# Moving the position-bias work of a two-layer decoder kernel: its loads and matmuls to the head of the queues, its stores to another DMA queue, and one semaphore for three weight loads

## The chip, the cores and the metric

The kernel runs on one core of one Trainium2 chip. The metric is the device time in microseconds (us) of one execution; lower is better. Everything is float32.

## The reference, cut to what matters

The program computes a decoder trunk of two layers on `x` (512 tokens, width 1024). Layer A is an RWKV7 time mix and a mixture of 32 experts; then keys and values are projected once from the residual stream; layer B is attention of three branches (compressed, selected, window) with a shared relative-position bias, and a second mixture of experts.

```python
h = h + rwkv7_time_mix(rms_norm(h, a_ln), ...)      # layer A
h = h + hier_moe(h, ...)
shared = nsa_shared_kv(h, kv_ln, kv_w, ...)          # six key/value parts, one projection
h = h + nsa_attention(rms_norm(h, b_ln), ..., rel_bias, *shared)
h = h + hier_moe(h, ...)
return rms_norm(h, final_ln)
```

Inside the time mix, six token-shifted mixes of the normed input feed projections: three small two-step ones for decay, `a` and gate (width 64, 64, 160), and three full 1024x1024 ones for k, v and r:

```python
xr, xw, xk, xv, xa, xg = (x + xx * mu[i] for i in range(6))
r, k, v = xr @ w_r, xk @ w_k, xv @ w_v
w = -softplus(-(w0 + tanh(xw @ w1) @ w2)) - 0.5
a = sigmoid(a0 + (xa @ a1) @ a2);  g = sigmoid(xg @ g1) @ g2
```

The bias is a table of 32 buckets by 16 heads, looked up by distance: `table[:, :, rel_bucket(tq[:, None] - pos)]`. It depends on nothing but `rel_bias`, so it can be made at any time before layer B.

## The kernel before, in words

Five engines run programs of their own, written out by hand, and meet only at semaphores. TensorE (PE) is `block.tensor`, ScalarE (ACT) `block.scalar`, VectorE (DVE) `block.vector`, GpSimd (POOL) `block.gpsimd`, SyncE (SP) `block.sync`. On each engine the order of the code is the order of the work: an instruction that waits holds all that stand behind it. SP issues nearly all DMAs; ACT issues some on a queue of its own. `arena` is one SBUF tensor cut into twelve regions of 4096 columns that many tiles share one after the other. Semaphores are reused: `GOES_ON` maps a later name onto an earlier one with an offset, so `kv_w_in` is the semaphore `lora2_in` from 64 on.

**The head.** SP issues `x`, `const`, `vec`, the first weights of the small projections (`w1l`, `a1l`, `g1l`, semaphore `lora1_in`), the three bias inputs (`fwd`, `rel`, `rev`, semaphore `bias_in`), the second weights (`lora2_in`), four row blocks of `a_wk`, and two stores of zeros into `y_rows` (L313). ACT squares and sums the four row blocks of `x` (L525), takes the root; DVE scales (L799); PE transposes the 4x8 blocks into the eight PSUM banks (`norm_transpose`, L1301; bank k holds column block k). ACT evacuates the even banks into `xT` (L553), DVE the odd ones (L822). DVE then makes the differences `xxT` (L834) and the mixes (L843, eight slots).

**The bias.** When all of `xT` is evacuated, PE makes the bias rows with four products of 33 contracted rows by 16 output rows into banks 4 to 7 (L1293 is the line of the helper `mm` that all products have). ACT copies them to `cmp_rows` and `rev_rows` (L562 to L564) and signals `rev_ev`. Much later, after the evacuations of the small projections, ACT issues two stores: `cmp_rows` to `cmp_dram`, and `rev_rows`, each row repeated 128 times, to `rev_dram` (L588, L589).

**The projections.** PE makes the first step of the small projections (banks 0 to 3), the second step (banks 4 to 7, 24 results), then for k and v eight row blocks each: block q is read from `wring[:, q % 4]`, a ring of four slots of 512 KB that SP fills (L322), and is multiplied with the mix of the same number into all eight banks. q runs from 0 to 7 for k, 8 to 15 for v, 16 to 23 for r. SP refills a slot when its use four blocks earlier is over:

```python
if q == 12:
    sp.wait_ge(sem("tr_done"), 8)
    sp.dma_start(head_of, ...).then_inc(sem("bias_in"), 16)
if q >= 20: ...
elif q >= 4:
    sp.wait_ge(sem("mix_used"), 24 + q - 3)
sp.dma_start(wring[:, q % 4, :], rows[k, :, :]).then_inc(sem(f"wring{q % 4}"), 16)
```

ACT evacuates k into region 8, waits for the `cmp_bias` store, and squares into region 6 (L601), where `cmp_rows` lies; it waits for `rev_out` before it evacuates v into region 9, where `rev_rows` lies. Then come the r projection, the scan over 64 packs, the output projection and the experts.

**Keys and values.** After the first experts POOL gathers their rows back in eight indirect DMAs (L501), DVE combines them (L1132), and the norm and its transposes follow (L1308, L695 to L697 on ACT, L1149 to L1151 on DVE). After the last gather SP issues the three parts of `kv_w`, 2 MB each (L372): the first on `kv_w0_in`, the others on `kv_w_in`. PE makes twelve results `kv(u)`: u 0 to 3 read part 0, u 4 to 7 part 1, u 8 to 11 part 2. Between `kv(3)` and `kv(4)` stand the eight query products, the gates and the compression MLP.

Of the kernel before, what the change touches and what calls it, by code (L numbers as in the profile page):

```python
# [10 lines left out]
P = 128  # L11
# [3 lines left out]
NK = D // P  # L15
# [60 lines left out]
def spread(ap, axis, n):  # L76

    ap = ap.unsqueeze(axis)
    return ap.broadcast_to([*ap.shape[:axis], n, *ap.shape[axis + 1:]])


def decoder_program(nc, d, out):
    stack = ExitStack()
    with stack:
# [5 lines left out]
        def sem(name):  # L90

            name = GOES_ON.get(name, (name, 0))[0]
            if name not in sems:
                sems[name] = stack.enter_context(nc.semaphore(name))
            return sems[name]

        def at(name, count):

            return count + GOES_ON.get(name, (name, 0))[1]
# [17 lines left out]
        def v8(name):  # L117
            at, n = VEC_AT[name]
            return vec[:, at:at + n]
# [6 lines left out]
        xT = region(1).rearrange("p (k t) -> p k t", k=NK)  # L126
# [6 lines left out]
        xn = region(5).rearrange("p (j c) -> p j c", j=NJ)  # L133
# [111 lines left out]
        w_kv = [region(i).rearrange("p (k n) -> p k n", k=NK) for i in (7, 8, 9)]  # L245
# [10 lines left out]
        fwd, rev = region(7)[0:33, 0:1024], region(7)[0:33, 1024:1664]  # L256
        rel = region(7)[0:33, 1664:1680]
        rev_rows = region(9)[0:NH, 3072:3712]
        cmp_rows = region(6)[0:NH, 2304:3328]
# [20 lines left out]
        rev_dram = nc.dram_tensor("rev_bias", (NH, P, 640), FP32, kind="Internal").ap()  # L280
        cmp_dram = nc.dram_tensor("cmp_bias", (NH, 1024), FP32, kind="Internal").ap()
# [9 lines left out]
        def _(sp):  # L291
            sp.dma_start(h, d["x"].rearrange("(j p) c -> p j c", p=P)).then_inc(sem("x_in"), 16)
            sp.dma_start(const[:, :], d["consts"]).then_inc(sem("const_in"), 16)
            sp.dma_start(vec[:, :], d["vecs"]).then_inc(sem("vec_in"), 16)
            sp.dma_start(w1l, d["a_w1"].rearrange("p (k n) -> p k n", k=NK)).then_inc(sem("lora1_in"), 16)
            sp.dma_start(a1l, d["a_a1"].rearrange("p (k n) -> p k n", k=NK)).then_inc(sem("lora1_in"), 16)
            sp.dma_start(g1l, d["a_g1"].rearrange("p (k n) -> p k n", k=NK)).then_inc(sem("lora1_in"), 16)
            sp.dma_start(fwd, d["bucket_fwd"]).then_inc(sem("bias_in"), 16)
            sp.dma_start(rel[0:32, :], d["rel_bias"]).then_inc(sem("bias_in"), 16)
            sp.dma_start(rev, d["bucket_rev"]).then_inc(sem("bias_in"), 16)  # L300
            sp.dma_start(w2l[0:64, :], d["a_w2"]).then_inc(sem("lora2_in"), 16)
            sp.dma_start(a2l[0:64, :], d["a_a2"]).then_inc(sem("lora2_in"), 16)
            sp.dma_start(g2l[:, :], d["a_g2"][0:128, :]).then_inc(sem("lora2_in"), 16)
# [2 lines left out]
            for i, w in enumerate(("a_wk", "a_wv", "a_wr")):  # L306
                rows = d[w].rearrange("(k p) n -> k p n", k=NK) if i < 2 else d[w]
                for k in range(NK):
                    q = 8 * i + k
                    if q == 4:  # L310
                        sp.wait_ge(sem("zero_rows"), 1)
                        for l in range(2):
                            sp.dma_start(y_rows[l][E * CAP:SLOTS, :].rearrange("(p q) c -> p q c", p=OVER * 8),  # L313
                                         spread(zero_rows[0:OVER * 8, :], 1, CAP // 8)).then_inc(sem("y_clear"), 16)
                    if q == 12:
                        sp.wait_ge(sem("tr_done"), 8)
                        sp.dma_start(head_of, d["head_of"].rearrange("h (m n) -> h m n", m=NP)).then_inc(sem("bias_in"), 16)
                    if q >= 20:
                        sp.wait_ge(sem("proj_mm"), q - 3)
# [3 lines that stand above are left out]
# [46 lines left out]
            overflow_sp(0)  # L369
            sp.wait_ge(sem("y_got7"), 16)  # L370
            for i in range(3):
                sp.dma_start(w_kv[i], d["kv_w"][i].rearrange("p (k n) -> p k n", k=NK)).then_inc(sem("kv_w_in" if i else "kv_w0_in"), 16)  # L372
            sp.dma_start(cmp_w2[0], d["cmp_k_w2x2"].rearrange("(s p) n -> p s n", p=P)).then_inc(sem("cmp_w2_in"), 16)
            sp.dma_start(cmp_w2[1], d["cmp_v_w2"].rearrange("(s p) n -> p s n", p=P)).then_inc(sem("cmp_w2_in"), 16)
            for i in range(2):
# [147 lines left out]
        def _(act):  # L523
# [25 lines left out]
            def norm_evacuate(i, dst, gain):  # L549

                for k in range(0, NK, 2):
                    act.wait_ge(sem("tr_done"), 8 * i + k + 1)
                    nc.scalar.activation(dst[:, k, :], bank[k][:, :], ACT.Copy,  # L553
                                         scale=gain[:, k:k + 1]).then_inc(sem("xT_act"), 1)

            act.wait_ge(sem("x_in"), 16)
            norm_squares(0, xn)
            act.wait_ge(sem("vec_in"), 16)
            norm_evacuate(0, xT, v8("a_ln"))
            act.wait_ge(sem("bias_mm"), 1)  # L560
            for i in range(2):
                nc.scalar.activation(cmp_rows[:, 512 * i:512 * i + 512], bank[4 + i][0:NH, :], ACT.Copy)  # L562
            nc.scalar.activation(rev_rows[:, 0:512], bank[6][0:NH, :], ACT.Copy, scale=-1.0)
            nc.scalar.activation(rev_rows[:, 512:640], bank[7][0:NH, 0:128], ACT.Copy, scale=-1.0).then_inc(sem("rev_ev"), 1)  # L564

            act.wait_ge(sem("lora_hid"), 1)
            nc.scalar.activation(hid_w[0:64, :], bank[0][0:64, :], ACT.Tanh).then_inc(sem("hid_ev"), 1)
# [15 lines left out]
                nc.scalar.activation(g_T[:, m, :], bank[4 + (3 * m + 2) % 4][:, :],  # L583
                                     ACT.Copy).then_inc(sem("lora_ev"), 1)

            act.wait_ge(sem("rev_ev"), 1)
            act.wait_ge(sem("y_clear"), 32)
            act.dma_start(cmp_dram, cmp_rows).then_inc(sem("cmp_bias"), 16)  # L588
            act.dma_start(rev_dram, spread(rev_rows, 1, P)).then_inc(sem("rev_out"), 16)  # L589
            for i, dst in enumerate((k_T, v_T)):  # L590
                for m in range(NP):
                    act.wait_ge(sem("proj_mm"), 8 * i + m + 1)
# [32 lines left out]
            for tick in range(PACKS + 11):  # L625
# [4 lines left out]
                for off, name, src, dst in (  # L630
# [8 lines left out]
                    n = tick - off  # L639
# [651 lines left out]
        def _(pe):  # L1291
            def mm(dst, lhsT, rhs, start=True, stop=True):
                return nc.tensor.matmul(dst, lhsT, rhs, start=start, stop=stop)  # L1293

            def norm_transpose(i, xn):

                for k in range(NK):
                    for j in range(NJ):
                        if k == 0:
                            pe.wait_ge(sem("xn_ready"), 4 * i + j + 1)  # L1300
                        last = nc.tensor.transpose(bank[k][:, P * j:P * j + P], xn[:, j, P * k:P * k + P], ident)  # L1301
                    last.then_inc(sem("tr_done"), 1)
# [6 lines left out]
                        if j == NJ - 1:  # L1309
                            last.then_inc(sem("tr_done"), 1)  # L1310

            pe.wait_ge(sem("const_in"), 16)
            norm_transpose(0, xn)

            pe.wait_ge(sem("xT_act"), 4)
            pe.wait_ge(sem("xT_dve"), 4)
            pe.wait_ge(sem("bias_in"), 48)
            pe.wait_ge(sem("rel_mask"), 1)
            for i in range(2):
                mm(bank[4 + i][0:NH, :], rel, fwd[:, 512 * i:512 * i + 512])  # L1320
            mm(bank[6][0:NH, :], rel, rev[:, 0:512])
            mm(bank[7][0:NH, 0:128], rel, rev[:, 512:640]).then_inc(sem("bias_mm"), 1)
            pe.wait_ge(sem("lora1_in"), 48)
            for i, parts in enumerate((((bank[0], w1l, 0, 64),), ((bank[1], a1l, 0, 64),),
                                       ((bank[2], g1l, 0, 128), (bank[3], g1l, 128, 160)))):
                for k in range(NK):
                    q = 8 * i + k
                    pe.wait_ge(sem("mix_ready"), q + 1)
                    for b, w, lo, hi in parts:
                        last = mm(b[0:hi - lo, :], w[:, k, lo:hi], mix[:, q % 8, :], k == 0, k == NK - 1)  # L1330
                    last.then_inc(sem("mix_used"), 1)
                pe.wait_ge(sem("mix_used"), 8 * i + 8)
                pe.sem_inc(sem("lora_hid"), 1)
            pe.wait_ge(sem("lora2_in"), 64)
            pe.wait_ge(sem("rev_ev"), 1)
            for m in range(NP):
                cols = slice(P * m, P * m + P)
                for i in range(3):
# [321 lines left out]
            pe.wait_ge(sem("xT_dve"), 9)  # L1660

            def kv(u):
                pe.wait_ge(sem("kv_w0_in"), 16)
                if u == 4:
                    pe.wait_ge(sem("kv_w_in"), at("kv_w_in", 32))
                if u >= 3:
                    evacuated = "kv_act" if u % 2 else "kv_dve"
                    pe.wait_ge(sem(evacuated), at(evacuated, (u - 3) // 2 + 1))
                b = bank[u % 3]
                if u < 8:  # L1670
                    col = 256 * (u // 2 % 2) + P * (u % 2)
                    for k in range(NK):
                        last = mm(b[:, :], w_kv[u // 4][:, k, col:col + P], xT_kv[:, k, :], k == 0, k == NK - 1)
                else:
                    j = u - 8
                    for v in range(2):
                        for k in range(NK):
                            last = mm(b[:, 256 * v:256 * v + 256], xT_kv[:, k, P * j:P * j + P],
                                      w_kv[2][:, k, 256 * v:256 * v + 256], k == 0, k == NK - 1)
                last.then_inc(sem("kv_mm"), 1)  # L1680
# [248 lines left out]
```

## Time and profile before

| | |
|---|---|
| Time, median of 3 runs | 2292.47 us (2291.64 to 2292.89) |
| Time of the profiled execution | 2291.64 us |
| Its span in the profile | 2289.8 us |
| PE busy | 2108.6 us, 92% |
| DVE, ACT, POOL busy | 732.4, 483.5, 282.9 us |
| Mean granted clock of TensorE | 0.967 of full speed |

The profile is of one execution. The span leaves out 1.8 us around it. Busy time of PE overlaps weight loads (PEld). "Idle before" is the time an engine had nothing to run just before an instruction, with what ended it. A DMA's time to landing runs from its issue until its semaphore is full, so it holds the time in which the transfer stood behind others. PEclk is the clock that TensorE was granted: 1.00 is 2.4 GHz, 0.50 is 1.2 GHz. DMA share is the mean busy share of the 16 DMA engines; in short stretches it can read a little over 1.

### The profile page before, as it was taken

Reading aid. Unit: us, or ns where it says so; the run is one execution under the profiler, and the core shown is the slowest. Engines: PE = TensorE matmul, PEld = TensorE weight load, DVE = VectorE, ACT = ScalarE, POOL = GpSimd, SP = SyncE. Lnnn points to the kernel's source line nnn. Section 1 sums busy time; section 2 is a strip of 40 time slices with the busy share of each in tenths; the row PEclk is TensorE's granted clock in tenths of the full one; section 3 lists DMA queues with packets and bytes.
Section 4 is the critical chain, followed back from the end, with each engine's and each line's share of the span. In section 5 each row is a group of like instructions: output and inputs, shape, how many; then the busy total and the mean of one; then the engine's idle time right before and its main releaser. Section 6 shows DMA issues by size and latency. Waiting matters only on the chain.

```text
span 2289.8 us, 30661 instructions
## 1 busy us (share of the span) xinstructions
PE 2108.6 (92%) x11820; PEld 1261.8 (55%) x11820; DVE 732.4 (32%) x1860; ACT 483.5 (21%) x1206; POOL 282.9 (12%) x569
## 2 busy tenths in 40 slices
PE   6999999999998799999999599999997999999994
PEld 2343389999983644444444246666646444444441
DVE  4212655555558321111111240346513211111113
ACT  2212244444431100000000110156611000000001
POOL 0000365555530000000000100001100000000001
PEclk9999999999999799999999799999997999999997
DMA  9371000000012679999999461100025799999994
GB/s 267 42 152 64 28 1 2 2 2 1 2 38 98 275 298 416 428 427 430 428 425 430 156 232 54 74 19 23 17 110 220 315 425 430 425 429 430 426 423 156
DMA packets 54453, 493.57 MB, mean 216 GB/s; under 512 B 8740, under 2 KB 13348, under 8 KB 37414
## 3 DMA queue, kind: packets, MB, share of 16 engines
q1 hardware_dynamic: 39670, 461.10, 49.2%
q10 hardware_dynamic: 12336, 22.09, 4.0%
q0 software_dynamic: 2304, 8.39, 1.0%
q8 instruction: 100, 1.64, 0.3%
q14 instruction: 43, 0.35, 0.0%
HBM read 458.46 MB, written 32.05 MB: 214 GB/s over the span
## 4 chain that ended last, share of the span: by engine, by line
PE 89%; DVE 5%; issue 2%; ACT 2%; DMA 1%; POOL 1%; ACTq 0%; DVEq 0%; POOLq 0%
PE bank L1293 85%; PE bank L1800 2%; DVE arena L1096 1%; PE bank L1522 1%; PE bank L1600 1%; DVE arena L1253 1%; PE bank L1301 1%; POOL arena L501 1%; DMA arena<-y_rows,ints 0%; DVE arena L799 0%; DMA arena<-x 0%; PE bank L1465 0%; ACT arena L525 0%; ACT arena L774 0%; DVE arena L1264 0%
## 5 line engine op out<-in xcount | busy, mean ns | idle before, releaser
L1293 PE MATMUL bank<-arena 128*128 128x128 f32 (+8 forms) x10232 | 1933.1, 417 | 69.4 <-DVE arena L1096 44.4
L1293 PEld LDWEIGHTS bank<-arena 128*128 128x128 f32 (+4 forms) x10232 | 1106.0, 173 | 831.3 <-issue 732.8
L643 ACT ACTIVATE arena<-bank 128x256 f32<-128x256 f32 (+3 forms) x512 | 176.6, 351 | 216.5 <-PE bank L1293 158.3
L671 ACT ACTIVATE arena<-bank 128x512 f32<-128x512 f32 x64 | 38.2, 597 | 823.2 <-PE bank L1293 823.2
L501 POOL DMA_INDIRECT arena<-y_rows,ints x16 | 17.9, 1116 | 1218.7 <-DMA y_rows<-arena 1214.5
L432 POOL TENSOR_TENSOR arena<-arena,const 128x128 f32<-128x128 f32 x384 | 147.9, 414 | 111.0 <-PE bank L1293 88.5
L1034 DVE TENSOR_TENSOR arena<-bank,vec 128x512 f32<-128x512 f32 x64 | 44.2, 691 | 346.3 <-PE bank L1293 346.3
L1088 DVE TENSOR_TENSOR arena<-arena,bank 128x256 f32<-128x256 f32 x64 | 26.9, 421 | 339.2 <-ACT arena L667 339.2
L930 DVE TENSOR_TENSOR arena<-bank,arena 128x128 f32<-128x128 f32 x256 | 70.4, 291 | 57.8 <-PE bank L1293 57.4
L774 ACT ACTIVATE arena<-arena,small 128x128 f32<-128x128 f32 (+3 forms) x128 | 70.4, 552 | 25.1 <-DVE small L1253 25.1
L1096 DVE COPY arena<-bank 128x256 f32<-128x256 f32 x64 | 26.9, 420 | 144.7 <-PE bank L1600 144.7
L843 DVE SCALAR_TENSOR_TENSOR arena<-arena,vec 128x512 f32<-128x512 f32 x48 | 34.4, 748 | 102.9 <-PE bank L1293 101.8
L1253 DVE CUSTOM_DVE_ANT_0 arena<-bank,arena 128x128 f32<-128x128 f32 (+3 forms) x128 | 57.4, 486 | 30.9 <-PE bank L1293 30.9
L1800 PE MATMUL bank<-const,arena 128*128 128x128 f32 x320 | 48.5, 282 | 10.4 <-DVE arena L1264 10.4
L1800 PEld LDWEIGHTS bank<-const,arena 128*128 128x128 f32 x320 | 33.8, 141 | 39.1 <-issue 26.3
L1293 PE MATMUL bank<-arena,const 128*128 128x512 f32 (+5 forms) x96 | 38.5, 546 | 16.6 <-DVE arena L1015 12.2
L525 ACT ACTIVATE arena<-arena 128x1024 f32<-128x1024 f32 x20 | 21.1, 1054 | 153.8 <-DVE arena L982 59.5
L667 ACT ACTIVATE arena<-bank 128x256 f32<-128x256 f32 x64 | 24.6, 384 | 120.2 <-issue 80.6
L517 POOL TENSOR_TENSOR arena<-arena 128x512 f32<-128x512 f32 x16 | 20.3, 1271 | 233.4 <-DVE arena L1280 233.4
L1293 PE MATMUL bank<-state,arena 128*128 128x128 f32 (+1 forms) x256 | 47.1, 315 | 2.1 <-DVE arena L822 1.9
L440 POOL TENSOR_TENSOR arena<-arena 128x512 f32<-128x512 f32 x8 | 12.6, 1571 | 249.3 <-DVE arena L888 249.3
L1301 PE MATMUL bank<-const,arena 128*128 128x128 f32 x96 | 19.2, 366 | 25.8 <-DVE arena L799 25.6
(198 smaller groups left out, 1077.4 us busy)
## 6 DMA issues: line engine op xcount, KB each, us to landing
arena<-m_w SPq DMA_DIRECT2D x64, 4096.0 KB, 21.0
arena<-m_w SPq DMA_DIRECT2D x64, 2048.0 KB, 13.6
y_rows<-arena ACTq DMA_DIRECT2D x128, 128.0 KB, 9.4
y_rows<-arena SPq DMA_DIRECT2D x2, 3840.0 KB, 41.8
arena<-kv_w SPq DMA_DIRECT2D x3, 2048.0 KB, 12.4
rev_bias<-arena ACTq DMA_DIRECT2D x1, 5120.0 KB, 55.6
arena<-a_wk SPq DMA_DIRECT2D x8, 512.0 KB, 16.1
arena<-a_wv SPq DMA_DIRECT2D x8, 512.0 KB, 3.4
```

What stands on the lines that cost most here:

```text
L432: nc_op = nc.gpsimd.tensor_tensor(dst.rearrange("p (a t) -> p a t", a=2), spread(src[:, m, c * C:c * C + C], 1, 2), mask, ALU.mult)
L501: nc.gpsimd.indirect_dma_start(out=y_got[:, q, :], out_offset=None, in_=y_rows[l], in_offset=bass.IndirectOffsetOnAxis(ap=slot_i[:, j, c:c ...
L643: nc.scalar.activation(dst(n), src, ACT.Copy).then_inc(sem("ev_" + name), 1)
L671: nc.scalar.activation(yb[:, n % 2, :], bank[6 + n % 2][:, :], ACT.Copy).then_inc(sem("yb_ready"), 1)
L774: last = nc.scalar.activation(probs[:, n % 3, a, 0:P * (j + 1)], probs[:, n % 3, a, 0:P * (j + 1)], ACT.Exp, scale=-1.0, bias=low[:, n % 3 ...
L930: nc.vector.tensor_tensor(dst(n), src, add(n), ALU.add).then_inc(sem("ev_x" + name), 1)
L1034: nc.vector.tensor_tensor(xgT[:, p % 2, 4 * q:4 * q + 4, :], bank[2 + q][:, :].rearrange("p (k t) -> p k t", k=4), spread(v8(f"m_ln{l}")[: ...
L1096: nc.vector.tensor_copy(hT[:, n % 2, :, :, :], bank[n % 2][:, 0:256].rearrange("p (i q t) -> p i q t", i=2, q=2)).then_inc(sem("h_ready"), 1)
L1253: last = nc.vector.tensor_tensor_reduce(out=probs[:, n % 3, a, 0:P * (j + 1)], in0=bank[2 * (n % 2) + a][:, 0:P * (j + 1)], in1=bias_h[:, ...
L1293: return nc.tensor.matmul(dst, lhsT, rhs, start=start, stop=stop)
L1301: last = nc.tensor.transpose(bank[k][:, P * j:P * j + P], xn[:, j, P * k:P * k + P], ident)
L1800: last = nc.tensor.transpose(bank[4 + a][:, P * s:P * s + P], probs[:, n % 3, a, P * s:P * s + P], ident)
```

## The change

Four edits of order and one of a semaphore:

1. SP issues the three bias inputs right behind `const`, ahead of `vec` and the `lora1` weights.
2. PE makes the bias products first, ahead of the transposes; ACT copies them out ahead of its evacuations of `xT`. PE waits for `rev_ev` before column block 4 of the transposes, since banks 4 to 7 are shared, and no longer ahead of the second step of the small projections. The wait for `lora1_in` stands ahead of those for `xT`.
3. The stores to `cmp_dram` and `rev_dram` are issued by SP at q = 12, behind a wait for `rev_ev`, and no longer by ACT. ACT's wait for `y_clear` there is gone.
4. All three parts of `kv_w` count on `kv_w_in`, and every `kv(u)` waits for all three.

```diff
@@ block.sync
             sp.dma_start(const[:, :], d["consts"]).then_inc(sem("const_in"), 16)
+            sp.dma_start(fwd, d["bucket_fwd"]).then_inc(sem("bias_in"), 16)
+            sp.dma_start(rel[0:32, :], d["rel_bias"]).then_inc(sem("bias_in"), 16)
+            sp.dma_start(rev, d["bucket_rev"]).then_inc(sem("bias_in"), 16)
             sp.dma_start(vec[:, :], d["vecs"]).then_inc(sem("vec_in"), 16)
...
             sp.dma_start(g1l, d["a_g1"].rearrange("p (k n) -> p k n", k=NK)).then_inc(sem("lora1_in"), 16)
-            sp.dma_start(fwd, d["bucket_fwd"]).then_inc(sem("bias_in"), 16)
-            sp.dma_start(rel[0:32, :], d["rel_bias"]).then_inc(sem("bias_in"), 16)
-            sp.dma_start(rev, d["bucket_rev"]).then_inc(sem("bias_in"), 16)
...
                     if q == 12:
+                        sp.wait_ge(sem("rev_ev"), 1)
+                        sp.dma_start(cmp_dram, cmp_rows).then_inc(sem("cmp_bias"), 16)
+                        sp.dma_start(rev_dram, spread(rev_rows, 1, P)).then_inc(sem("rev_out"), 16)
                         sp.wait_ge(sem("tr_done"), 8)
...
-                sp.dma_start(w_kv[i], ...).then_inc(sem("kv_w_in" if i else "kv_w0_in"), 16)
+                sp.dma_start(w_kv[i], ...).then_inc(sem("kv_w_in"), 16)
@@ block.scalar
             norm_squares(0, xn)
-            act.wait_ge(sem("vec_in"), 16)
-            norm_evacuate(0, xT, v8("a_ln"))
             act.wait_ge(sem("bias_mm"), 1)
...
             nc.scalar.activation(rev_rows[:, 512:640], bank[7][0:NH, 0:128], ACT.Copy, scale=-1.0).then_inc(sem("rev_ev"), 1)
+            act.wait_ge(sem("vec_in"), 16)
+            norm_evacuate(0, xT, v8("a_ln"))
...
-            act.wait_ge(sem("rev_ev"), 1)
-            act.wait_ge(sem("y_clear"), 32)
-            act.dma_start(cmp_dram, cmp_rows).then_inc(sem("cmp_bias"), 16)
-            act.dma_start(rev_dram, spread(rev_rows, 1, P)).then_inc(sem("rev_out"), 16)
@@ block.tensor
                 for k in range(NK):
+                    if i == 0 and k == 4:
+                        pe.wait_ge(sem("rev_ev"), 1)
...
-            pe.wait_ge(sem("const_in"), 16)
-            norm_transpose(0, xn)
-
-            pe.wait_ge(sem("xT_act"), 4)
-            pe.wait_ge(sem("xT_dve"), 4)
             pe.wait_ge(sem("bias_in"), 48)
             pe.wait_ge(sem("rel_mask"), 1)
...
             mm(bank[7][0:NH, 0:128], rel, rev[:, 512:640]).then_inc(sem("bias_mm"), 1)
+            pe.wait_ge(sem("const_in"), 16)
+            norm_transpose(0, xn)
+
             pe.wait_ge(sem("lora1_in"), 48)
+            pe.wait_ge(sem("xT_act"), 4)
+            pe.wait_ge(sem("xT_dve"), 4)
...
             pe.wait_ge(sem("lora2_in"), 64)
-            pe.wait_ge(sem("rev_ev"), 1)
...
             def kv(u):
-                pe.wait_ge(sem("kv_w0_in"), 16)
-                if u == 4:
-                    pe.wait_ge(sem("kv_w_in"), at("kv_w_in", 32))
+                pe.wait_ge(sem("kv_w_in"), at("kv_w_in", 48))
```

## Rows read from the trace of the kernel before

**Rows 1.** The page: GB/s of the DMAs in 40 equal slices.
```profile
GB/s 267 42 152 64 28 1 2 2 2 1 2 38 98 275 298 416 428 427 430 428 425 430 156 232 54 74 19 23 17 110 220 315 425 430 425 429 430 426 423 156
```

**Rows 2.** Chain that ended last, 0 to 140 us: start, duration, what.
```profile
17.48 4.70 PE bank L1301 x29
...
23.06 4.42 DVE arena L834
...
28.50 9.72 PE bank L1293 x16
...
95.02 45.12 PE bank L1293 x104
```

**Rows 3.** Timeline, 17 to 28 us: start, duration, instruction.
```profile
21.77 0.69 ACT L553 ACTIVATE arena<-bank,vec 128x512 f32<-128x512 f32 x1 [0.18 <-PE bank L1301]
23.06 2.95 PE L1293 MATMUL bank<-arena 33*16 33x512 f32 x8 [0.89 <-ACT arena L553]
26.04 1.06 ACT L562 ACTIVATE arena<-bank 16x512 f32<-16x512 f32 x2 [3.59 <-PE bank L1293]
27.49 0.25 ACT L564 ACTIVATE arena<-bank 16x128 f32<-16x128 f32 x1
```

**Rows 4.** Stretches, PE alone: length, busy, PEclk, DMA share, GB/s.
```profile
18.00:20.00 2.00, 2.00 (x11) 1.00 1.03 264
20.00:22.00 2.00, 2.00 (x19) 1.00 1.00 317
27.00:28.00 1.00, 0.00 (x0) 0.51 1.01 348
33.00:34.00 1.00, 1.00 (x2) 0.57 0.92 279
98.00:101.00 3.00, 3.00 (x8) 1.00 0.95 103
1323.00:1324.00 1.00, 1.00 (x3) 0.50 1.04 442
```

**Rows 5.** DMAs of the head: issues in the timeline; KB, us to landing.
```profile
1.22 0.49 SPq L293 DMA_DIRECT2D const<-consts  x1
5.07 0.58 SPq L301 DMA_DIRECT2D arena<-a_w  x1
const<-consts SPq DMA_DIRECT2D x1, 971.0 KB, 9.9
vec<-vecs SPq DMA_DIRECT2D x1, 72.0 KB, 9.5
arena<-a_w SPq DMA_DIRECT2D x1, 256.0 KB, 12.4
```

**Rows 6.** The same two views, 94 to 180 us.
```profile
150.47 0.33 SPq L322 DMA_DIRECT2D arena<-a_wv  x1
157.90 0.34 SPq L322 DMA_DIRECT2D arena<-a_wv  x1
178.50 0.33 SPq L322 DMA_DIRECT2D arena<-a_wv  x1
arena<-a_wv SPq DMA_DIRECT2D x1, 512.0 KB, 3.4
rev_bias<-arena ACTq DMA_DIRECT2D x1, 5120.0 KB, 55.6
```

**Rows 7.** Timeline and DMA issues about the start of the key/value products.
```profile
1321.26 11.08 PE L1293 MATMUL bank<-arena 128*128 128x512 f32 x22 [2.87 <-ACT arena L697]
1311.69 1.29 SPq L372 DMA_DIRECT2D arena<-kv_w  x3
arena<-kv_w SPq DMA_DIRECT2D x1, 2048.0 KB, 7.9
arena<-kv_w SPq DMA_DIRECT2D x1, 2048.0 KB, 19.0
```

**Rows 8.** Whom SP waited for: total us, times, longest.
```profile
SPq L325 <- DVE state L951: 430.7, 1, 430.7
```

More of the change, by code:

```diff
@@ L371, in _ @@
             for i in range(3):
-                sp.dma_start(w_kv[i], d["kv_w"][i].rearrange("p (k n) -> p k n", k=NK)).then_inc(sem("kv_w_in" if i else "kv_w0_in"), 16)
+                sp.dma_start(w_kv[i], d["kv_w"][i].rearrange("p (k n) -> p k n", k=NK)).then_inc(sem("kv_w_in"), 16)
             sp.dma_start(cmp_w2[0], d["cmp_k_w2x2"].rearrange("(s p) n -> p s n", p=P)).then_inc(sem("cmp_w2_in"), 16)
```

## The prediction

> **What bounds the kernel now.** I read the page first, then the chain that ended last about each edit, the timeline and the stretches there, and the DMAs' times to landing. The span is 2289.8 us and the time of this execution 2291.64 us, as the table above has them; the sum is made against the latter, which lies 0.8 us under the median of the three runs. Four places matter.
>
> In the head the chain runs through the transposes (17.48 to 22.18), DVE's difference (23.06 to 27.48) and the first small products from 28.50 [rows 2]. The bias products (23.06 to 26.01) and ACT's copies of them (26.04 to 27.74) lie under that difference [rows 3]: today they cost nothing. In the k projection PE has work without a gap, 95.02 to 140.14 [rows 2], while the `rev_dram` store is under way. In the v projection SP's refills tell PE's pace: the slot of block 8 is free at 157.90, that of block 11 at 178.50, so a block takes 6.87 us, and PE wants block 12 at 178.50 [rows 6]. At 1321.26 PE begins the key/value products; what it waited for last was the evacuation of `xT_b`, not the weights [rows 7].
>
> **Edit 3, the stores, is the largest.** `rev_dram` takes 5120 KB, 55.6 us from issue to landing on ACT's queue [rows 6]. With little beside it the DMA engines move 103 GB/s at a share of 0.95 [rows 4], so the transfer is slow by itself: 5.24 MB / 103 GB/s = 50.9 us. SP now issues it at q = 12, right behind the refill for block 11 (150.47), and the refill for block 12 (157.90), which moved 512 KB in 3.4 us before [rows 6], stands behind it on one queue. Do transfers of one queue overtake? `vec` is 72 KB and took 9.5 us, landing at 11.3, 0.2 us after `const` ahead of it (1.22 + 9.9 = 11.1) [rows 5]. The three parts of `kv_w`, issued within 1.3 us, took 7.9 us for the first and 19.0 for the last [rows 7]. They stay in order. So: block 11's load lands at 150.47 + 3.5 = 154.0, taking 3.5 us for the refills of that time; the store drains until 154.0 + 50.9 = 204.9; block 12 follows at the 400 GB/s and more that big loads reach [rows 1] (1.3 us), landing at 206.2. PE wants it at 178.5: a stall of **27.7 us**. Blocks 13 to 15 stand in the same queue and come 1.3 us apart against 6.87 of work, so only one stall. If the store keeps its 55.6 us from an issue at 151.2, the stall is 29.6 us. Below, if it went at the 264 GB/s that the mixed traffic of the head reached [rows 4], it would be done at 173.9, block 12 at 175.2, and the stall would be nothing; I take 27.7, since the row of this transfer by itself says 103.
>
> Here the Trainium skill speaks both ways. "DMA: Bandwidth & Descriptors", section "Issuing engines are not separate DMA queues", says that DMAs from all issuing engines run on the same 16 DMA engines and interleave, and that another issuer saves only sequencer time; by that the move costs nothing, which is the first rival's result. The same page, "Queues, rings and completion order", gives SP and ACT a ring each on every DMA engine, taken in ring order; by that the sum stands. The trace agrees with order within a queue (`vec`, 9.5 us).
>
> What else hangs on this edit: SP's wait for `rev_ev` is long met at 150. ACT's squares of k wait for `cmp_dram`, 64 KB, issued at 150.9 and no longer at 94: a few us late, but PE wants them at the end of v, 50 us on. ACT's wait for `rev_out` ahead of v's evacuation is met at 205, and v ends past 230. `head_of` lands behind the store too, and is wanted only in the r projection. Taking the store away from the k projection's loads brings nothing, since PE had no gap there [rows 2]. The issue slots freed on ACT's queue were after its last small evacuation, with nothing waiting.
>
> PE idles in the stall, so its clock falls. Before, the clock read 0.51 from 27, with PE idle since 26.0, and rose in 33 to 34, so from 28.50 PE worked some 5.2 us at half clock; at 1323 to 1324 it was 0.50, from PE's start at 1321.26 some 2.8 us [rows 4, 7]. Half of such a stretch is lost: 1.4 to 2.6 us, taken as **2.0**.
>
> **Edit 4, one semaphore.** The third part of `kv_w` is issued near 1312.55 (the last of three within 1.29 us) and lands 19.0 later, at 1331.5 [rows 7]. Before, `kv(0)` started at 1321.26; now it starts at 1331.5: **10.3 us**. Nothing fills the gap, as transposes and evacuations are done. Later waits (`w_q`, the compression weights) were met before PE came and get more room, so they give nothing back and take nothing. PE idles some 13 us ahead instead of 3; it paid 1.4 us of half clock before [rows 4] and may pay up to 2.6: **+0.6**, between 0 and 1.2.
>
> **Edits 1 and 2, the head.** The bias inputs, 216.5 KB, now follow `const`. From `const`'s landing at 11.1 to that of `w2l` at 5.07 + 12.4 = 17.5 [rows 5], 1697 KB landed, so pro rata they take 0.8 us; at the slowest rate, 103 GB/s, 2.2. I take 1.5: bias products start at 12.7. Are they fast there? The clock column says 1.00, but transposes passed at 11 in two us from 18 and at 19 from 20 [rows 4], so PE was at half speed until about 20. In fast state the eight passes took 2.95 us [rows 3], the six long ones 0.43 each; at half speed six of 0.85 and two of 0.21 are 5.5 us, so transposes start at 18.3. Their input was whole at 17.48, with 3 of 32 done [rows 2]. If PE turns fast 2.5 us on, as 17.48 to 20.0, the 32 take 2.5 us for 12 and 2.1 for 20, ending at 22.9, **+0.8** to 22.18; if it stays slow, 6.8 us, 25.1, +2.9. I take +1.8. Column block 4 waits for `rev_ev`: products done at 18.5, copies 1.7 us [rows 3], 20.2, when the first 16 transposes still run (18.3 + 3.0). ACT's first evacuation of `xT` waits behind these copies and would have started near 19.2; its four, 0.69 us each [rows 3], keep up with transposes that take 0.85 us a block at half speed. The wait for `lora1_in` and the one dropped ahead of the second step are met before PE arrives: 0. `vec` and `w1l` land 1.5 us later, past 5 us ahead of use. The next half-clock stretch could be 2.8 us instead of 5.2, so 0 to -1.2; I take -0.6. Head: **+1.2**, from +2.9 down to -3.4, the lower end if the bias products lift the clock early and keep it: half speed for 4.0 us (between the 2.8 and 5.2 above), then the rest of the passes fast; transposes from 17.5 take 3.4 us and wait 0.2 for `rev_ev`; ACT, free of its copies at 19.4, ends its four evacuations at 22.2, so DVE's difference starts near 22.3 against 23.06 (-0.8), and the 2.6 us of half clock at 28.50 are saved.
>
> Sum: 1.2 + 27.7 + 2.0 + 10.3 + 0.6 = 41.8; 2291.64 + 41.8 = **2333.4 us**. Its own bounds: -3.4 + 27.7 + 1.4 + 10.3 + 0 = 36.0, and 2.9 + 29.6 + 2.6 + 10.3 + 1.2 = 46.6, so 2328 to 2338.
>
> **The rivals.** (a) The store does not block block 12: SP's later loads overtake, or it drains faster alone. Block 12 then needs under 20.6 us from issue, and PE never waits. For it: the refills beside the store met their use, PE without gap [rows 2]. Against: they were on another queue, and the order rows above. Time: 2291.64 + 1.2 + 10.9 = 2303.7. (b) The third part of `kv_w` is in time, say since the landing figure lags the data PE needs: 41.8 - 10.9 = 30.9, 2322.5. Against: PE's wait is on that very count. (c) Not slower: the expert stages give the stalls back. They run at 425 to 430 GB/s [rows 1], bound by loads; if their loads went on in the stalls, PE would find them ahead. It decides once some 37 us of loads (16 MB) are pulled forward. Time 2292. Against: SP stands at L325 for 430.7 us until the scan's last pack is done [rows 8] before it loads anything for that stage, and in layer B it waits for the last attention output; both move with the stalls.
>
> **How the numbers follow.** The forecast has 0.82, (a) 0.10, (b) 0.04, (c) 0.02, and 0.02 is for causes unseen. Faster or slower by 0.2%, 4.6 us, is about what can be told from no change. All but (c) and part of the rest are slower: 0.97; same 0.02; faster 0.01. The range reaches from (b)'s side to some above the own bound, in case the loads behind the store are slowed as well: 2320 to 2341.
>
> **What would show it.** Store: PE without work from about 180 to 207, waiting on `wring0`, and block 12's load landing some 50 us after issue. Head: bias passes near 12.7, each 0.85 us, first dense transposes near 18.3. Keys: PE's first product at about the landing of the third part, 10 us later against the last transposes than before. Wrong it would be if the a_wv load passes the store in its own queue, if the store runs at another rate on SP's queue, or if the bias passes start fast.

## The result and the profile after

| | before | after |
|---|---|---|
| Time, median | 2292.68 us (4 runs, 2291.64 to 2295.15) | 2332.72 us (4 runs, 2331.40 to 2333.34) |
| Time of the profiled execution | 2291.64 us | 2332.69 us |
| Its span | 2289.8 us | 2330.9 us |
| PE busy | 2108.6 us | 2113.9 us |

The ratio is 1.0172, 95% interval 1.0154 to 1.0190: 40.0 us slower by the medians and 41.1 by the two profiled executions (2332.69 - 2291.64), against 41.8 forecast on the profiled one (2333.4). PE did 5 us more of busy time and stood still for the rest. Whom PE waited for says where, from the table of waits of the kernel after: the engine and line that waited, whom for, total us, times, longest. First 0 to 320 us, then 1300 to 1560 us:

```profile
PE bank L1293 <- DMA arena<-a_wv: 28.2, 1, 28.2
PE bank L1293 <- DMA arena<-bucket_rev: 12.2, 1, 12.2
...
PE bank L1293 <- DMA arena<-kv_w: 10.9, 1, 10.9
```

No such wait for a weight stood there before. The middle one is the start of the kernel, where PE had no work before either (its first product then began at 15.6).

**The v projection.** SP's queue and the DMAs of the kernel after, which answer to [rows 6]:

```profile
151.30 0.43 SPq L317 DMA_DIRECT2D cmp_bias<-arena  x1
151.77 0.65 SPq L318 DMA_DIRECT2D rev_bias<-arena  x1
152.46 17.07 SPq L320 DMA_DIRECT2D arena<-head_of  x1
169.58 18.31 SPq L325 DMA_DIRECT2D arena<-a_wv  x4
rev_bias<-arena SPq DMA_DIRECT2D x1, 5120.0 KB, 53.8
arena<-a_wv SPq DMA_DIRECT2D x1, 512.0 KB, 37.4
```

`rev_dram` landed at 151.77 + 53.8 = 205.6, and block 12 at 169.58 + 37.4 = 207.0. The same load took 3.4 us before. The sum had 206.2, on a head 0.7 us shorter. One row is new: the issue of `head_of`, 0.43 us before, held SP for 17.07 us behind the store, so block 12 was issued at 169.6 and not at 158.6. It was still early by 9 us for PE, and changed nothing, since the load had to stand behind the store anyway. The chain of the kernel after shows the stall and what follows:

```profile
95.69 55.22 PE bank L1293 x128
...
151.20 18.38 PE bank L1293 x43
169.58 37.40 DMA arena<-a_wv
206.98 0.14 issue
207.12 29.52 PE bank L1293 x64
```

Half a projection takes 55.22 / 2 = 27.6 us at full clock (the k projection, first row); after the stall it took 29.5. The stretches of PE in the kernel after (length, busy, PEclk, DMA share, GB/s) show why:

```profile
205.00:207.00 2.00, 0.00 (x0) 0.50 0.98 393
207.00:209.00 2.00, 1.88 (x3) 0.50 0.93 379
209.00:211.00 2.00, 2.00 (x4) 0.56 0.22 88
211.00:213.00 2.00, 2.00 (x6) 1.00 0.00 0
```

**The head.** Chain of the kernel after, which answers to [rows 2]: bias products, transposes, DVE's difference, the mixes.

```profile
12.23 5.72 PE bank L1293 x8
17.96 6.14 PE bank L1303 x32
...
24.98 4.42 DVE arena L834
...
29.52 9.37 DVE arena L843 x14
38.89 0.13 issue
39.03 7.07 PE bank L1293 x16
```

The eight bias passes took 5.72 us where they had taken 2.95 [rows 3]: half speed, as costed. The transposes ended at 24.10, 1.9 us later than before. But the second small projection began at 39.03, against 28.50 + 9.72 + 0.14 = 38.36 before [rows 2]: 0.7 us is left. One pair of profiles is little for such a difference. Over the runs below, in which the transposes are not touched by edits 1 and 2, they ended between 22.2 and 23.6 us (seven profiles), and the one of the kernel before is the earliest. Where neither edits 1 and 2 nor extra products are in the head, the second small projection began at 37.8 to 38.4 (before, e1, e2, e8; 38.1 in the mean); with edits 1 and 2 it began at 39.0 to 39.9 (seven profiles, 39.3 in the mean). So the head costs 0.7 in this pair and 1.2 between the means.

**Keys and values.** Timeline and DMA issues of the kernel after, to be held against [rows 7]:

```profile
1345.02 1.29 SPq L375 DMA_DIRECT2D arena<-kv_w  x3
1362.90 77.38 PE L1293 MATMUL bank<-arena 128*128 128x512 f32 x174 [10.92 <-DMA arena<-kv_w]
arena<-kv_w SPq DMA_DIRECT2D x1, 2048.0 KB, 16.9
```

From issue to PE's first product it is 17.9 us, where it was 9.6 (1321.26 - 1311.69): 8.3 more. The third part landed after 16.9 us and no longer after 19.0. PE then worked at half clock until some 1367.9 us, so for 5.0 us, where it was 2.8 before [rows 4, 7]:

```profile
1364.00:1366.00 2.00, 2.00 (x4) 0.50 1.49 141
1366.00:1368.00 2.00, 2.00 (x3) 0.53 1.30 272
```

### The profile page after: what moved, and what is told of

It reads as the page before. It is cut to its first block, busy times and chain, and to the rows that moved or that the text cites. A ratio compares the mean times of both kernels' runs of the same rounds, so it can differ in the third digit from the quotient of the medians.

```text
span 2330.9 us, 30660 instructions
## 1 busy us (share of the span) xinstructions
PE 2113.9 (91%) x11820; PEld 1264.5 (54%) x11820; DVE 732.4 (31%) x1860; ACT 483.3 (21%) x1206; POOL 284.2 (12%) x569
## 4 chain that ended last, share of the span: by engine, by line
PE 87%; DVE 5%; DMA 3%; issue 2%; ACT 1%; POOL 1%; ACTq 0%; SPq 0%; DVEq 0%; POOLq 0%
PE bank L1293 83%; DMA arena<-a_wv 2%; PE bank L1799 2%; DVE arena L1096 1%; PE bank L1523 1%; PE bank L1601 1%; PE bank L1303 1%; DVE arena L1253 1%; DMA arena<-kv_w 1%; POOL arena L504 1%; DMA arena<-y_rows,ints 1%; DMA arena<-bucket_rev 0%; DVE arena L843 0%; PE bank L1466 0%; ACT arena L774 0%
## 5 line engine op out<-in xcount | busy, mean ns | idle before, releaser
L1253 DVE CUSTOM_DVE_ANT_0 arena<-bank,arena 128x128 f32<-128x128 f32 (+3 forms) x128 | 57.4, 487 | 30.9 <-PE bank L1293 30.9
L1799 PE MATMUL bank<-const,arena 128*128 128x128 f32 x320 | 48.5, 282 | 10.4 <-DVE arena L1264 10.4
L1293 PEld LDWEIGHTS bank<-state,arena 128*128 128x128 f32 x256 | 43.5, 244 | 2.6 <-issue 2.3
## 6 DMA issues: line engine op xcount, KB each, us to landing
rev_bias<-arena SPq DMA_DIRECT2D x1, 5120.0 KB, 53.8
```

Of the source, the lines that this page charges most:

```text
L1253: last = nc.vector.tensor_tensor_reduce(out=probs[:, n % 3, a, 0:P * (j + 1)], in0=bank[2 * (n % 2) + a][:, 0:P * (j + 1)], in1=bias_h[:, ...
L1799: last = nc.tensor.transpose(bank[4 + a][:, P * s:P * s + P], probs[:, n % 3, a, P * s:P * s + P], ident)
```

## The experiments

"Before" is the kernel before, run again on the same chip beside each group: 2293.56, 2293.53 and 2293.83 us in the median of 17 or 18 runs, spread from 2288.9 to 2295.3. Two kernels that differ by less than some 2 us are not told apart by one execution each.

| kernel | median us | ratio to before, 95% |
|---|---|---|
| e1_stores_on_sp | 2324.54 | 1.0134 (1.0118 to 1.0149) |
| e2_one_kv_semaphore | 2299.95 | 1.0029 (1.0019 to 1.0040) |
| e3_bias_first | 2293.61 | 1.0000 (0.9991 to 1.0009) |
| e4_refills_on_act | 2304.38 | 1.0044 (1.0029 to 1.0060) |
| e5_stores_at_block4 | 2326.12 | 1.0109 (1.0061 to 1.0156) |
| e6_store_split | 2304.87 | 1.0046 (1.0030 to 1.0061) |
| e7_warm_head | 2290.89 | 0.9990 (0.9981 to 0.9999) |
| e8_two_kv_semaphores | 2300.68 | 1.0032 (1.0021 to 1.0044) |
| e9_stores_after_clear | 2300.18 | 1.0032 (1.0020 to 1.0044) |
| e10_dense_then_bias | 2290.73 | 0.9986 (0.9977 to 0.9995) |
| e12_all_but_stores | 2301.62 | 1.0034 (1.0021 to 1.0047) |

**One edit at a time.** e1_stores_on_sp is edit 3 alone on the kernel before:

```diff
                     if q == 12:
+                        sp.wait_ge(sem("rev_ev"), 1)
+                        sp.dma_start(cmp_dram, cmp_rows)...
+                        sp.dma_start(rev_dram, spread(rev_rows, 1, P))...
...
-            act.dma_start(cmp_dram, cmp_rows)...
-            act.dma_start(rev_dram, spread(rev_rows, 1, P))...
```

> Edit 3 alone on the kernel before. Theory (order in SP's queue): the head and the key/value start stay as before, PE stands some 27.7 us at block 12 of the v projection and then works a stretch at half clock, +29.7 us in all, 2322 us. Rival (the 16 DMA engines are shared by all queues, so the issuer does not matter): no stall, +0 to 1 us, 2293 us.

+31.0 us. PE waited 29.2 us for `a_wv`, and the second half of v took 30.75 us, 3.1 more than at full clock. In its profile the store took 54.3 us to land. The stores are thus three quarters of the whole, and the rival of the shared engines falls, and with it the reading in the prediction by which a change of issuer costs nothing: the measurement decides.

e2_one_kv_semaphore is edit 4 alone:

```diff
-                sp.dma_start(w_kv[i], ...).then_inc(sem("kv_w_in" if i else "kv_w0_in"), 16)
+                sp.dma_start(w_kv[i], ...).then_inc(sem("kv_w_in"), 16)
...
-                pe.wait_ge(sem("kv_w0_in"), 16)
-                if u == 4:
-                    pe.wait_ge(sem("kv_w_in"), at("kv_w_in", 32))
+                pe.wait_ge(sem("kv_w_in"), at("kv_w_in", 48))
```

> Edit 4 alone on the kernel before. Theory: kv(0) waits for the last of three loads, 8 to 10.3 us later than before, with up to 1.2 us of half clock, +9 to +11 us, 2302.5 us. Rival (the wait is mostly covered and the 10 us seen in the changed kernel come from its shifted expert stage): under +4 us.

+6.4 us (4.4 to 9.2 by the interval), less in the median than the theory had, though above the rival. The profile has PE's start at 1329.31, 8.05 us later than before, and the third part landing 16.9 us after its issue:

```profile
1329.31 11.24 PE L1293 MATMUL bank<-arena 128*128 128x512 f32 x22 [10.30 <-DMA arena<-kv_w]
```

e3_bias_first is edits 1 and 2 alone (the diff of the change without its parts on the stores and on `kv_w`).

> Edits 1 and 2 alone: bias inputs and products first, stores on ACT as before, kv_w on two semaphores. Theory: transposes end 1.9 us later, but the first small product then runs into a shorter half-clock stretch and the head costs +0.7 us, 2293.2 us, inside what can be told from no change. Rival (the 1.9 us go through to the end): 2294.4 us.

No difference: 2293.61 against 2293.56, and the interval reaches 2 us to each side, so 0.7 cannot be told from 0 or from the rival's 1.9. That the 1.9 us shrink is seen in the traces only: in e3's the transposes end at 24.1 us and the second projection begins at 39.05, as in the changed kernel's.

e12_all_but_stores is the changed kernel with the stores back on ACT:

> The changed kernel with edit 3 undone (stores on ACT as before), so edits 1, 2 and 4. Theory (the parts add up: 0 for the head, 6 to 8 for the semaphore): 2300 to 2302 us, and the stores' share in the changed kernel is the rest, some 31 us. Rival (the parts interact): outside 2298 to 2304.

2301.62, +7.8. Against the changed kernel's 2332.72 the stores are worth 31.1, or 32.2 if each is taken against the kernel before that ran beside it (40.0 - 7.8); alone they were worth 31.0 (27 to 34 by the interval). The parts add up. 31.0 + 6.4 + 0 = 37.4, with 40.0 measured, within the intervals.

**Is it the order of the queue?** e4_refills_on_act leaves the store on SP and takes the four loads behind it to ACT's queue:

```diff
                     if q == 12: ...
+                    if 12 <= q < 16:
+                        continue
...
# block.scalar, behind the squares of k
+                    for q in range(12, 16):
+                        act.wait_ge(sem("mix_used"), 24 + q - 3)
+                        act.dma_start(wring[:, q % 4, :], <row block q - 8 of a_wv>).then_inc(sem(f"wring{q % 4}"), 16)
```

> The changed kernel, with the refills of blocks 12 to 15 issued by ACT on its own queue; the stores stay on SP. Theory (order in one queue): these loads no longer stand behind the store and land within 14 to 20 us of issue, as loads beside the store on another queue did; PE's stall of 28 us shrinks to 0 to 2, and the time to 2303 us. Rival (the store starves every load, whatever the queue): the stall stays near 28 us, 2332 us.

2304.38: 28.3 us of the changed kernel's loss are gone (29.2 against the kernels before beside each), and no wait of PE for `a_wv` is left. Its DMAs from 150 to 200 us:

```profile
rev_bias<-arena SPq DMA_DIRECT2D x1, 5120.0 KB, 55.1
arena<-a_wv ACTq DMA_DIRECT2D x4, 512.0 KB, 16.0
```

The store drains as slowly as ever, the four loads run beside it in 16 us each, and PE has 20.6. So here the transfers contend, but the loads wait for the whole store only in its own queue. This is what the Trainium skill says in "DMA: Bandwidth & Descriptors", "Queues, rings and completion order": SP and ACT have a ring each on every DMA engine, taken in ring order. The trace agrees, with 16.0 us on the other queue against 37.4 on the same.

e6_store_split halves what stands ahead:

```diff
-                        sp.dma_start(rev_dram, spread(rev_rows, 1, P)).then_inc(sem("rev_out"), 16)
+                        sp.dma_start(rev_dram[:, 0:64, :], spread(rev_rows, 1, 64)).then_inc(sem("rev_out"), 16)
...
# block.scalar, where the store stood before the change; each waiter of rev_out waits for both
+            act.dma_start(rev_dram[:, 64:128, :], spread(rev_rows, 1, 64)).then_inc(sem("rev_out2"), 16)
```

> The changed kernel, with the store of rev_dram cut in two: 64 of the 128 copies on SP at block 12, the other 64 on ACT where they stood before the change, on a semaphore of their own. Theory (the stall is the drain of what stands ahead): the SP half drains in 26 us instead of 51, and the stall falls from 28 us to some 2 to 3; about 2306 us. Rival (the stall is a fixed cost of a full queue or of the issue that was held up for 17 us): it stays above 15 us.

2304.87. The issue of `head_of` is back at 0.76 us, and PE waits 2.6 us, where 2 to 3 were expected:

```profile
152.85 0.76 SPq L320 DMA_DIRECT2D arena<-head_of  x1
PE bank L1298 <- DMA arena<-a_wv: 2.6, 1, 2.6
rev_bias<-arena SPq DMA_DIRECT2D x1, 2560.0 KB, 28.0
```

Half the bytes, half the time (28.0 against 53.8): the stall is the drain less the 20.6 us of slack.

**Can the store be on SP's queue at no cost?** e5_stores_at_block4 issues it earlier:

```diff
+                    if q == 4:
+                        sp.wait_ge(sem("rev_ev"), 1)
+                        sp.dma_start(cmp_dram, cmp_rows)...
+                        sp.dma_start(rev_dram, spread(rev_rows, 1, P))...
                     if q == 12:
-                        (the same three lines)
```

> The changed kernel, with SP's two stores moved from block 12 to block 4, behind the two stores of zeros. Theory (order in one queue, so what counts is what is issued behind the store and when it is wanted): the zero stores land at 61, rev_dram drains by some 112 us, block 4 is issued at 103 and lands near 114, and PE wants it at 123; no stall, and the time is that of the changed kernel less 30 us, 2303 us, although the store is on SP's queue. Rival (the store on SP's queue costs its drain wherever it stands): a stall of some 20 us or more remains.

This missed. Three of four runs took 2325.2 to 2328.0 us, one took 2301.4; one of the three was profiled, and why the fourth escaped is not shown. In the profile (2327.07 us) PE does not wait for a refill; the time is lost earlier, in a wait I had left out of the sum. DVE's first scan waits for the zero stores (`y_clear`), which stand just ahead of the bias stores. The second of them, in e5 and in the kernel before:

```profile
y_rows<-arena SPq DMA_DIRECT2D x1, 3840.0 KB, 68.8
```

```profile
y_rows<-arena SPq DMA_DIRECT2D x1, 3840.0 KB, 49.8
```

It landed 68.8 us after its issue and not 49.8 as in the kernel before, though nothing had been put ahead of it, only behind. The chain of e5 shows the time until DVE was released, whose releaser the chain does not name, DVE's scan wait (L853), and PE's work after it. The table of waits names it (last row):

```profile
46.96 32.47 another core or an unknown queue
79.43 0.04 DVEq L853
...
81.57 36.95 PE bank L1294 x38
```

```profile
DVE arena L854 <- DMA y_rows<-arena: 32.6, 1, 32.6
```

The scan began at 79.5 and no longer at 64.1. PE waited 5.5 us for what follows from it and then worked at half clock up to 120. The k projection began at 119.19, where it was 95.69 in the changed kernel: of these 23.5 us the wait is 5.5 and the half clock nearly all the rest (half of 36.95 is 18.5). Two stretches of e5, inside that time and after it:

```profile
95.00:100.00 5.00, 5.00 (x6) 0.50 0.64 99
...
125.00:130.00 5.00, 5.00 (x13) 1.00 0.14 26
```

(These two rows are those of PE alone.) The clock rose only in the k projection that followed. Here the order of the queue was thus not the order of completion: with a long transfer behind it, the semaphore of the one ahead came 19 us later. The same page of the Trainium skill, "Two DMAs through the same engine are not ordered", says that descriptors start in order but are pipelined, so that an earlier write may finish later; no run here shows by which engine the zero stores were late.

e9_stores_after_clear puts one wait ahead of them:

```diff
                     if q == 4:
+                        sp.wait_ge(sem("y_clear"), 32)
                         sp.wait_ge(sem("rev_ev"), 1)
```

> As e5_stores_at_block4, but SP waits for both stores of zeros (y_clear) before it issues the two stores. What e5 showed: with rev_dram queued behind them, the zero stores completed at 79.4 us instead of 61, DVE's first scan waits for them, PE stood and its clock fell. Theory (that wait was the whole excess of e5): zero stores done at 61, the scan as in the kernel before, rev_dram done near 115, block 4 lands near 117 against 123 wanted, no stall; 2303 us in all runs. Rival (the store in SP's queue costs even then): above 2310 us.

2300.18 in the median, 2302.29 at most: what e12 takes, whose stores are on ACT. This confirms where e5 lost its time, and the store on SP's queue costs nothing that can be told once nothing wanted soon stands behind or just ahead of it. Its issue and landing:

```profile
61.48 0.64 SPq L319 DMA_DIRECT2D rev_bias<-arena  x1
rev_bias<-arena SPq DMA_DIRECT2D x1, 5120.0 KB, 53.0
```

**The third part of `kv_w`.** e8_two_kv_semaphores keeps both semaphores and waits for both at every `kv(u)`:

```diff
                 pe.wait_ge(sem("kv_w0_in"), 16)
-                if u == 4:
-                    pe.wait_ge(sem("kv_w_in"), at("kv_w_in", 32))
+                pe.wait_ge(sem("kv_w_in"), at("kv_w_in", 32))
```

> The kernel before, where every kv(u) waits for both semaphores, so for all three parts, without merging them. Theory A (the third part lands at 16.9 us instead of 19.0 because PE is not yet at work while it lands): landing 16.9, kv(0) 8 us later than before, +6 to +8 us. Theory B (the earlier landing comes from the single semaphore): landing 19.0, kv(0) 10.3 us later, +10 us.

2300.68, +7.2, and the landing is 17.5 us. Over all profiles of this study, the third part took 18.4 to 19.3 us where PE began `kv(0)` on part 0 (before, e1, e3, e7, e10, e11) and 16.9 to 17.5 where PE waited (after, e2, e4, e5, e6, e8, e9, e12). So it is not the merged semaphore that makes the landing early. That PE's reading of SBUF is what delays it otherwise would be a guess from this split, and one figure speaks against it: in the first 16 us after the issue the DMAs moved 383 and 385 GB/s where PE began early (before, e3) and 386 and 382 where it waited (e2, e8), so the 2 us arise in the last of the packets only. The cause stays open.

**The half-clock stretch.** In the kernel before PE worked 5.2 us at half clock from 28.50 [rows 4]. e7_warm_head fills the gap ahead of it:

```diff
             mm(bank[7][0:NH, 0:128], rel, rev[:, 512:640]).then_inc(sem("bias_mm"), 1)
+            for i in range(3):
+                mm(bank[0][:, :], ident, cst("scan_keep"))
             pe.wait_ge(sem("lora1_in"), 48)
```

> The kernel before, with three extra products of 128x128 by 512 into bank 0 (overwritten later) between the bias products and the first small product, where PE had 2.5 us without work. Theory (the half-clock stretch of 5.2 us from 28.50 comes from that idle time and costs half of itself): the clock stays at 1.00, the first step of the small projections ends 2.7 us earlier, 2291 us against 2293.5 of the kernel before. Rival (the stretch is not tied to the idle time, or the 2.7 us are lost again to DVE's mixes): no change or up to 0.3 us more.

2290.89, 2.6 us faster in the median, but the profiled execution took 2294.68 and its clock had fallen all the same, during the bias products. e11_warm_head_again is the same kernel:

> e7_warm_head once more, for a second profile of it, since its profiled execution was the slowest of its eleven. Theory (in the faster executions the clock stays up across 28.5 us): PEclk 1.00 from 28 to 34 and a time near 2290. Rival (the gain lies elsewhere, or is chance): PEclk 0.50 in 28 to 33 again at a time near 2290.

2289.90 us, with the clock up. The first two rows are of e7's profile, the last two of e11's:

```profile
26.00:28.00 2.00, 2.00 (x5) 0.66 0.99 365
28.00:30.00 2.00, 2.00 (x4) 0.50 0.90 201
```

```profile
28.00:30.00 2.00, 2.00 (x6) 1.00 0.90 201
30.00:32.00 2.00, 2.00 (x6) 1.00 0.95 211
```

e10_dense_then_bias has the three products ahead of the bias products:

> The kernel before with the three extra dense products of e7_warm_head, now ahead of the bias products and no longer behind them. Theory (any work holds the clock): as e7, 2.6 us faster than the kernel before. Rival (only dense work just ahead of 28.5 us helps; the bias products do not hold the clock, as in the profile of e7, where it fell during them): like the kernel before, within 1 us.

2290.73, ratio 0.9986 (0.9977 to 0.9995), 3.1 us faster than the kernel before (1.1 to 5.3 by the interval) and some 42 faster than the changed one. Its profile has PEclk 1.00 from 22 to 38 and the second small projection at 37.29 (38.36 before), though its transposes ended at 23.50 and not at 22.18:

```profile
24.42 12.73 PE bank L1293 x30
37.15 0.14 issue
37.29 7.07 PE bank L1293 x16
```

The theory holds here and the rival falls, in the median; in this one profile the gain at the second small projection is 1.1 us, since its transposes ended 1.3 later than in that of the kernel before. Whether dense work must stand ahead of the bias products or behind them stays open: e7 and e10 do not differ (2290.89 and 2290.73), and e7 was seen both ways. These two are the only versions that beat both kernels, by little over a tenth of a percent.

## Why the prediction was right, and where its terms were off

- **The store, 27.7 us.** PE waited 28.2. The steps held one by one: order within SP's queue, a drain by itself near 51 us and 53.8 with its latency, one stall only, no gain in the k projection. What was not foreseen is SP's 17.07 us at `head_of`; it cost nothing here.
- **Half clock after the stall, 2.0 us.** 29.5 against 27.6: 1.9. In e1 it was 3.1, above the 2.6 that bounded the term.
- **`kv_w`, 10.3 + 0.6 us.** This is the term that was mis-sized. The start of `kv(0)` moved by 8.3 us in the profile of the changed kernel and by 8.05 in e2; timed alone the edit cost 6.4 to 7.2. The landing of 19.0 us was read from a run in which PE was at work beside the load, and in all that wait for it the landing is 16.9 to 17.5. The half-clock share was 1.1 against 0.6, just inside its bound of 1.2: 5.0 us at half clock where it was 2.8. But its reason, a longer idle time ahead, is not borne out. With the short wait of 2.87 us ahead this stretch lasted 2.8 us in two profiles (before, e10) and 6.0 to 6.2 in four (e1, e3, e7, e11); with 10.3 to 11.3 us of waiting it lasted 3.1 (e2) to 5.7. What the clock takes here differs by up to 1.7 us from one execution to the next, whichever the wait.
- **The head, +1.2 us.** Bias products at 12.23 (12.7 forecast), all at half speed, transposes ending 1.9 us later (+1.8); the half-clock stretch that follows was shorter, as allowed for, and took back 1.2 where 0.6 was taken. That is 0.7 us in this pair, 1.2 between the means of all profiles, and 0 +- 2 timed: the size of the term holds.
- **Rivals.** (a), loads overtaking the store, falls by e1 and e4. (b), the third part in time, falls by e2 and e8. (c), the expert stages giving the stalls back, falls too: `a_wo`'s issue was 30.9 us later than before and the first of layer B's experts 41.1.
- **The sum.** As measured in this pair, the terms give 28.2 + 1.9 + 8.3 + 1.1 + 0.7 = 40.2 us, where the sum had 41.8. That the profiled time came within 0.7 us of the forecast is in part luck. From the first expert load to the issue of `kv_w` it was 578.4 us before and 581.2 after, 2.8 more in a stretch that no edit touches; over all fourteen profiles it read 577.5 to 581.4, with e8, whose head is that of the kernel before, at 580.8 and e9, whose head is the changed one, at 577.5. And the sum was made against an execution that lies 1.0 us below the median of its four runs.

## What to carry to other kernels

A queue of DMAs behaved as a line here: before a long transfer is moved to another issuer, list what is issued behind it until it has drained, with the time at which each is wanted; the price is the drain less that slack (28 us here, 2.6 with half the bytes, nothing that can be told at another place). List what is just ahead as well, since its completion can come late with a long transfer behind it. And loads that are wanted in order should keep a count of their own each, for one shared count makes the first use wait for the last.

## What the runs showed of the hardware that was not expected

- The issue of a 64 KB load behind the 5120 KB store held SP for 17.07 us (16.58 in e1, 23.40 in e4; 0.43 before, 0.76 behind half the store).
- A store of 3840 KB completed after 68.8 us instead of 49.8 when the 5120 KB store was queued behind it (one profile, of a kernel of whose four runs one did not show the loss).
- The third of three 2048 KB loads landed 16.9 to 17.5 us after its issue with PE idle and 18.4 to 19.3 with PE at work on the part loaded first, at the same DMA rate over the first 16 us.
- At the start of the key/value products PE worked 2.8 to 6.2 us at half clock, with no relation to the 2.9 or 10.3 to 11.3 us that it had waited ahead of them.
- In e5 PE went on at half clock from 81.6 us through the whole second step of the small projections, 36.95 us, and came back in the k projection; after the 28 us stall in the v projection it was back at full clock within some 4 us of work.
